# A two-layer decoder trunk on one core: expert weights stationary and v blocks moving in the dense value products

## The edit

Before, each block of the dense half is 8 products: 128 columns of `vblk` stationary, the 256 token columns of `spread` moving; the result lies with value columns on the partitions, so that ScalarE copies it to SBUF (`vout`) and TensorE transposes it into the banks of the gathered sum, once VectorE has read those. After, each block is 4 products: for each tile the 128 x 128 weights of `spread` stationary, and 512 columns of `vblk` moving. The result lies with tokens on the partitions, and VectorE reads it from PSUM banks 0 to 3. The copies and transposes are gone, and the loop over blocks is written out as 128 blocks of straight code.

```diff
-        vout = at("vout", 64 * K, [P, VB, T * P])
...
+        def dense(t):
+
+            return ps[:, 2 * t:2 * t + 2, :].rearrange("p b n -> p (b n)")
...
@@ ScalarE
-                a.wait_ge(vblk_used, NKEYS * (l + 1) + VRING)
-                for b in range(4):
-                    a.copy(vout[:, 2 * b:2 * b + 2, :], ps[:, b, :].rearrange("p (k n) -> p k n", n=T * P)
-                           ).then_inc(vout_moved, 1)
...
@@ TensorE
-                def expert_block(r, at_, it, first=False):
-
-                    pe.wait_ge(vblk_in[r], it * 16 + 16 * (l * (NKEYS // VRING) + 1))
-                    for c in range(VB):
-                        last = pe.matmul(ps[:, c // 2, (c % 2) * T * P:(c % 2 + 1) * T * P],
-                                         vblk[:, r, c * P:(c + 1) * P], spread[:, :, at_, :],
-                                         start=first and c % 2 == 0, stop=False,
-                                         skip_group_check=True)
+                for e in range(NKEYS):
+                    pe.wait_ge(vblk_in[e % VRING], 16 * ((l * NKEYS + e) // VRING + 1))
+                    for t in range(T):
+                        for h in range((D - VG) // GROUP):
+                            last = pe.matmul(dense(t)[:, h * GROUP:(h + 1) * GROUP], spread[:, t, e, :],
+                                             vblk[:, e % VRING, h * GROUP:(h + 1) * GROUP],
+                                             start=(e == 0), stop=(e == NKEYS - 1), skip_group_check=True)
                     last.then_inc(vblk_used, 1)
-
-                for r in range(VRING):
-                    expert_block(r, slice(r, r + 1), 0, first=(r == 0))
-                with pe.Fori(1, NKEYS // VRING) as it:
-                    for r in range(VRING):
-                        expert_block(r, bass.ds(it * VRING + r, 1), it)
-
-
-                pe.wait_ge(vout_moved, 4 * (l + 1))
-                for t in range(T):
-                    pe.wait_ge(gathered, T * l + t + 1)
-                    for c in range(VB):
-                        last = pe.transpose(vsum(t)[:, c * P:(c + 1) * P], vout[:, c, t * P:(t + 1) * P], ident[:])
-                    last.then_inc(vout_turned, 1)
...
@@ VectorE
-                ins = v.scalar_tensor_tensor(out=xs, in0=xs, scalar=ALPHA, in1=vsum(t), op0=ALU.mult, op1=ALU.add)
+                ins = v.scalar_tensor_tensor(out=xs, in0=xs, scalar=ALPHA, in1=dense(t) if half else vsum(t),
+                                             op0=ALU.mult, op1=ALU.add)
...
-                for t in range(T):
-                    v.wait_ge(vout_turned, T * l + t + 1)
+                v.wait_ge(vblk_used, NKEYS * (l + 1) + VRING)
+                for t in range(T):
                     add_half(l, t, 1)
```

More of the change, by code:

```diff
@@ L309, in decoder_trunk @@
         gathered = sem("gathered")
-        vout_moved = sem("vout_moved")
-        vout_turned = sem("vout_turned")
         dots_kept = sem("dots_kept")
```

## The program it belongs to

```python
D_MODEL = 2048; SEQ = 256; DEPTH = 2
P_HEADS = 8; N_KEYS = 128; N_EXPERTS = N_KEYS * N_KEYS; P_TOPK = 16

def peer_ffn(x, w_q, subkeys, u, v):
    ...
    def chunk(xc):                                   # 128 tokens
        ...
        best, pos = lax.top_k(cand, P_TOPK)
        experts = jnp.take_along_axis(cand_idx, pos, axis=-1)
        g = jax.nn.softmax(best, axis=-1).reshape(T, P_HEADS * P_TOPK)
        e = experts.reshape(T, P_HEADS * P_TOPK)     # 128 experts for each token
        ue = u[e]
        ve = v[e]
        act = jax.nn.gelu(jnp.einsum('ted,td->te', ue, xc), approximate=False)
        h = (g * act).astype(x.dtype)
        return jnp.einsum('te,ted->td', h, ve)
    ...
# in each layer:
#   x = layer_norm(ALPHA * x + mix, ln1_g[i], ln1_b[i])
#   ffn = peer_ffn(x, peer_w_q[i], peer_subkeys[i], peer_u[i], peer_v[i])
#   x = layer_norm(ALPHA * x + ffn, ln2_g[i], ln2_b[i])
```

## Where the time went without the edit

| what | value |
|---|---|
| time, median of 3 | 3603.18 us (3601.34 to 3604.1) |
| the profiled execution | 3596.89 us, its span 3594.7 us |
| busy share of the span | VectorE 75%, GpSimd 58%, TensorE 57%, weight loads 51%, ScalarE 26% |
| granted TensorE clock, mean of the span | 0.762 |
| read from HBM | 1090.73 MB, 304 GB/s over the span |
| chain that ended last, by engine | VectorE 44%, DMA 21%, TensorE 15%, issue 9%, GpSimd 7%, ScalarE 2% |

### Profiler output for the unedited kernel

One profiled execution on the slowest core, in us unless ns is written; L12 is line 12 of the kernel. 1 busy time (PEld: TensorE's weight loads), 2 busy tenths in 40 slices (PEclk: granted clock), 3 DMA queues, 4 the chain that ended last, 5 costly groups with the idle time before them and its releaser, 6 DMA issues.

```text
span 3594.7 us, 38882 instructions
## 1 busy us (share of the span) xinstructions
PE 2057.3 (57%) x11260; PEld 1846.3 (51%) x11260; DVE 2703.1 (75%) x3790; ACT 939.1 (26%) x2025; POOL 2078.0 (58%) x1446
## 2 busy tenths in 40 slices
PE   7888620013102699997899898510023003799995
PEld 7767520013102588886888777510013003688884
DVE  3754999999999855556466656999999999755556
ACT  3544200049403400000455433100069205300000
POOL 4336877767787444343644356877767786434343
PEclk9999765555555699998899999855555556799997
DMA  6344889999999899998545455889999998899996
GB/s 208 112 135 138 319 313 376 374 366 375 377 403 338 304 373 368 362 384 324 181 148 152 130 169 167 295 356 375 374 364 373 376 396 318 318 371 371 368 383 249
DMA packets 260466, 1094.82 MB, mean 305 GB/s; under 512 B 25728, under 2 KB 26368, under 8 KB 193280
## 3 DMA queue, kind: packets, MB, share of 16 engines
q0 software_dynamic: 147456, 805.37, 57.7%
q1 hardware_dynamic: 110880, 283.15, 23.3%
q10 hardware_dynamic: 2016, 4.93, 0.4%
HBM read 1090.73 MB, written 2.10 MB: 304 GB/s over the span
## 4 chain that ended last, share of the span: by engine, by line
DVE 44%; DMA 21%; PE 15%; issue 9%; POOL 7%; ACT 2%; DVEq 0%; POOLq 0%; SPq 0%; ACTq 0%
DVE ring L1277 23%; DMA vring<-in_peer_v_dram,idxs 18%; DVE ps L1324 6%; PE ps L829 5%; PE ps L830 5%; PE ps L831 5%; POOL ring L468 4%; DMA ring<-in_peer_u_dram,idxs 2%; DVE onehot L1310 2%; ACT prob L634 1%; DVE topi L1219 1%; DVE pos L1219 1%; DVE top L1216 1%; ACT w_hi L563 1%; POOL w_lo L445 1%
## 5 line engine op out<-in xcount | busy, mean ns | idle before, releaser
L1277 DVE CUSTOM_DVE_ANT_0 ring<-ring,xt 128x2048 f32<-128x2048 f32 x512 | 1186.5, 2373 | 45.8 <-DMA ring<-in_peer_u_dram,idxs 29.6
L468 POOL DMA_INDIRECT ring<-in_peer_u_dram,idxs x512 | 964.8, 1884 | 360.6 <-DVE act L1277 180.2
L1324 DVE SCALAR_TENSOR_TENSOR ps<-vring,act,ps 128x1024 f32<-128x1024 f32 x456 | 587.7, 1289 | 414.8 <-DMA vring<-in_peer_v_dram,idxs 406.4
L998 PE MATMUL ps<-spread,vblk 128*128 (+1 forms) x4096 | 887.1, 380 | 1.3 <-ACT spread L710 1.3
L998 PEld LDWEIGHTS ps<-spread,vblk 128*128 128x128 f32 x4096 | 779.9, 190 | 108.4 <-ACT spread L710 1.9
L492 POOL DMA_INDIRECT vring<-in_peer_v_dram,idxs x456 | 435.4, 955 | 612.6 <-DVE ps L1324 521.0
L445 POOL TENSOR_TENSOR w_lo<-raw,w_hi 128x512 fp32r<-128x512 f32 (+1 forms) x264 | 486.4, 1850 | 435.3 <-ACT w_hi L563 415.3
L971 PE MATMUL ps<-ident,pickf 128*128 128x128 f32 x8 | 2.8, 447 | 868.6 <-DVE act L1298 868.6
L983 PE MATMUL ps<-onehot 128*128 128x128 f32 x1024 | 237.2, 425 | 397.6 <-ACT spread L710 267.7
L829 PE MATMUL ps<-xT_hi,w_hi 128*128 128x256 f32 x1312 | 393.4, 300 | 112.3 <-POOL w_lo L445 96.1
L971 PEld LDWEIGHTS ps<-ident,pickf 128*128 128x128 f32 x8 | 1.2, 204 | 869.5 <-DVE act L1298 869.5
(11 more groups left out here) (157 smaller groups left out, 2503.6 us busy)
## 6 DMA issues: line engine op xcount, KB each, us to landing
vblk<-in_peer_v_dram SPq DMA_DIRECT2D x256, 512.0 KB, 6.7
raw<-in_b_w_qkv_dram SPq DMA_DIRECT2D x96, 512.0 KB, 3.8
raw<-in_peer_w_q_dram SPq DMA_DIRECT2D x64, 512.0 KB, 4.6
raw<-in_a_w_qkv_dram SPq DMA_DIRECT2D x40, 512.0 KB, 3.8
raw<-in_a_w_o_dram SPq DMA_DIRECT2D x32, 512.0 KB, 3.9
raw<-in_b_w_o_dram SPq DMA_DIRECT2D x32, 512.0 KB, 4.6
ring<-in_peer_u_dram,idxs POOLq DMA_INDIRECT x512, 9.2
vring<-in_peer_v_dram,idxs POOLq DMA_INDIRECT x456, 6.9
```

What stands on the lines that cost most here:

```text
L468: pool.indirect_dma_start(out=ring[:, r, :], out_offset=None, in_=peer_u.rearrange("l e d -> (l e) d"), in_offset=bass.IndirectOffsetOnAxi ...
L998: last = pe.matmul(ps[:, c // 2, (c % 2) * T * P:(c % 2 + 1) * T * P], vblk[:, r, c * P:(c + 1) * P], spread[:, :, at_, :], start=first an ...
L1277: v.tensor_tensor_reduce(ring[:, r, :], ring[:, r, :], xt[:, t, :], 1.0, 0.0, ALU.mult, ALU.add, act8[:, r:r + 1]).then_inc(slot_free, 1)
L1324: v.scalar_tensor_tensor(out=acc, in0=vslot(j), scalar=act[:, t, bass.ds(it * stride + col + r, 1)], in1=acc, op0=ALU.mult, op1=ALU.add).t ...
```

## Measured

About level: a run takes 0.17% more time than it did.

| | before | after |
|---|---|---|
| time, median of 14 | 3603.14 us (3596.49 to 3609.72) | 3608.99 us (3603.05 to 3615.45) |
| the profiled execution | 3596.89 us, span 3594.7 us | 3611.85 us, span 3609.7 us |

The ratio is 1.0017, 95% interval [1.0009, 1.0025]: a loss of 5.9 us that is small but outside the noise. Single executions of one kernel differ by 12 and 13 us in these two series and by up to 23 us in a later one, so the two profiled ones overstate it (15.0 us between their spans).

The account below looks back on a forecast made before the run. The prediction took VectorE's gathered adds, waiting for DMA with the engines 0.99 busy, to set the end, not TensorE. Removed copies and transposes counted 0, a longer gather tail at most +1 us a layer: 3603.2 + 0 to 2 = 3604 us, range 3597 to 3612.

Parts of the forecast that it names:

- the sum: Whole kernel: 3603.2 us before plus 0 to 2 us for the change, giving 3604 us.
- TensorE is not the limit of the stage: Dense stage: VectorE's gathered adds, waiting for DMA, end last, 13.2 us after TensorE's last product.
- The copies on ScalarE and the transposes: Ahead of the last gathered add: removing ScalarE's copies (2.05 us per layer) and the transposes is worth 0.
- The new products keep TensorE's time: Dense blocks: 8 records of 512 columns take 3.44 us like 16 of 256, at best 1% less.
- Weight loads: TensorE's dense products: loads, 88% busy, are already hidden and halve in number.
- A shorter TensorE stage costs up to 1 us a layer: Gathers' tail: TensorE gaining 4 us a layer leaves gathers a longer tail alone, at most +1 us a layer.
- Straight code would hurt by stalling TensorE: Dense stage: code fetch stalls TensorE 0.3 us per block (assumed), 25 us a layer after slack, 3653 us; slower overall 0.11.

## Looking back

### Why the prediction was right in its time, and wrong in what sets it

The prediction was 3604 us, 3597 to 3612, most likely within 0.2%. The time is 3608.99 us, 5.9 us above the 3603.14 us of before, ratio 1.0017 [1.0009, 1.0025]. It lies in the range, but the loss is three times the most that the sum allowed for (2 us), and it comes from a source that stood at nothing in the sum: what the written out code does to the gathers. That the time fell into the range is luck as far as the cause goes.

**The main cause is that the dense products were written out as straight code instead of a loop.** With the old products and only the loop written out, the kernel took 3611.43 us beside 3601.25, ratio 1.0019 [1.0008, 1.0030]. With the new products put back into a loop it took 3601.61 us beside the same 3601.25, ratio 1.0005 [0.9994, 1.0016]. Those two were timed side by side, and their means are 9.5 us apart (5 to 14 at 95%). For the old products the cost of straight code is clear of the noise; for the new ones it is less firm, as the loop's interval overlaps that of the change, and the loop used the weights of four blocks for all. The stages in the traces bear out the order: from the first dense product to the last gathered add, ten stages of five kernels with a loop took 454.0 to 461.2 us, eight stages of four kernels with straight code 461.7 to 471.0 us. The exception is the changed kernel with an eighth of its dense columns left out, also straight code: 455.8 and 455.3 us, at another pace of TensorE.

**TensorE is not the limit of the stage: right.** Before, its last product ended 13 to 19 us ahead of the last gathered add; after it is 24 to 27 us. The copies on ScalarE and the transposes that the change removed bought nothing, as foreseen: behind the last add VectorE ran on without a gap both before and after.

**The new products keep TensorE's time: right.** It was forecast that half as many records with twice the columns take the same time or 1% less; TensorE's part of the stage went from 442.4 and 444.9 to 439.5 and 441.6 us, 0.7% less (442.1 and 439.6 us for the same products in a loop). Weight loads fell from 389 to 194 us in a stage and gave nothing, since they had been hidden.

**A shorter TensorE stage costs up to 1 us a layer: wrong in its sign where it was tested, at a much larger size.** The step took the rate of the DMA engines to be the same at any pace of the blocks, so that gathers pushed back would only run later in a slower tail. With an eighth of the dense columns left out TensorE ended the stage 52 us sooner, and the kernel took 3593.41 us, where a rate that stays the same would have made it 3643: ratio 0.9977 [0.9966, 0.9989]. The tail was about as slow as assumed (266 GB/s alone), but the rate in the shared part rose from 369 to 388 GB/s. Whether that is the denser requests for blocks or something else of a shorter stage was not separated. In proportion (the two stages 21 us shorter for 109 us less of TensorE), the 6 us by which this change shortened TensorE's two parts would be a gain of about 1 us, an estimate, so it doesn't explain the loss. At this small size even the sign is open: with TensorE's parts made 11.6 and 7.3 us longer by one more product in each third block, the stages were 1.9 and 5.0 us shorter than in the changed kernel, and the time, ratio 1.0007 [0.9997, 1.0018] to the kernel before, could not be told from either.

**Straight code would hurt by stalling TensorE: the cost was looked for on the wrong engine.** The strongest way to slower was a fetch that holds TensorE for 0.3 us in each block, 3653 us. TensorE did not stall: it was busy for 439.49 of 439.50 us, and its 128 blocks took 439.5 and 441.6 us in straight code, 442.1 and 439.6 us in the loop. The Trainium skill ("Runtime: NRT & Kernel Launch", section "Instruction fetch mechanics") says that TensorE's instructions come in blocks of 16 KiB, fetched ahead, and that crossing a block is "mostly hidden". For TensorE the trace agrees, with 8 packets of 16 KB in a stage and no longer stage. What the forecast left at nothing is what these packets, or something else of the straight code, do to the gathers, which set the end: VectorE waited 420.0 us for gathered rows, against 406.4.

**How the code reaches the gathers: argued, not shown.** A 16 KB packet of code took 0.96 us where the gathers' 4 KB packets take 0.16 us, and all transfers together lost 0.45 us (standard error 0.11) in the 16 us behind such a packet. The change adds 7 and 6 of them in its two dense stages: 13 x 0.45 = 5.9 us, beside 5.9 us measured; that the two agree so closely is chance, as the standard error alone allows 3 to 9 us and the two profiled executions differ by 12.9 us in these stages. The Trainium skill ("DMA: Bandwidth & Descriptors", section "Queues, rings and completion order") says that a DMA engine serves its queues in turn and drains a whole packet of one before it goes to the next. If the code holds up one engine in this way, a gather that is spread over all engines would land when the last of them has delivered. No run here showed a single engine.

Two things speak for the packet rather than the bytes or the executed instructions. Written out waits on idle ScalarE brought 0.38 MB of code into a stage, but as 8 KB packets of mostly 0.31 us, and the gathers ended 0.7 and 2.3 us later than with the same waits in a loop. Waits on TensorE in a loop left the gathers at 459.9 and 454.2 us, and the same waits in straight code, with 24 packets, at 466.2 and 468.8; but TensorE's part was 458 us in straight code and 467 in the loop, so its pace differed too.

Three things speak against a simple price per packet. With 24 packets instead of 8 in a stage the new products' stages were only 2.6 and 0.2 us longer (466.2 and 468.8 against 463.6 and 468.6 us), where 16 x 0.45 would be 7 us. The timed loss of the old products in straight code is 7 us by its ratio and 10 by the medians, below the 13.5 us of its 30 additional packets at 0.45 us. And the same reading behind ScalarE's 8 KB packets gives 0.2 us (standard error 0.15) for each, or 9 us for 46 of them, though with them a stage was at most 2.3 us longer. That it is the packets, and what one costs, is not shown; another effect of straight code on TensorE has not been excluded.

### What to carry to other kernels

When a stage is set by transfers at a DMA share of 0.98, look at the instruction queues of the DMA view too: here unrolling an engine that had slack brought nothing and cost 6 to 10 us of 3600, while its code passed through the same DMA engines. Judge an unrolling by the wait of the engine that ends last (here VectorE's for gathered rows, 420.0 against 406.4 us), not by the unrolled engine's own busy time. And do not take the rate of the DMA engines in a shared stage as a constant when the pace of one of its users changes (369 GB/s became 388); measure it at another pace first.

### What the runs showed of the hardware

- Code of TensorE came in packets of 16 KB that took 0.96 us; code of ScalarE in packets of 8 KB, mostly 0.31 us. With 0.38 MB of the second kind in a stage the gathers ended after 458.8 us, with 0.26 MB of the first after 471.0 us.
- ScalarE took about 79 ns for a written out instruction of two waits that were long satisfied (6,144 in 485 us) and 83 ns in a loop of 32 such instructions (512 us).
- A block of four float32 products of 512 columns, two records each, took 3.43 us (439.5 us for 128) at clock 1.00, against 3.46 us for eight products of 256 columns. Weight loads of 190 ns were hidden in both.
- With the dense stage an eighth shorter, the 16 DMA engines moved 388 GB/s at a share of 1.00, against 369 at 0.98.
